# Projections of the first layer in another order, with its recurrence and attention taken in steps between their tiles

## The diff under test

The first layer's projections are taken as f, q, i, attention keys, attention queries, attention values, gate, where they were q and f, i, gate with attention queries and keys, attention values. The gate arithmetic, the ten recurrence steps, the norm of the recurrence's output and the ten attention steps stand in the programs of TensorE, VectorE and ScalarE between tiles of these projections. The recurrence's scratch moves to two slots beside the ring and to the attention's PSUM banks, the attention's result to a place of its own, and `out` takes its second half of input features first. At the start `mem` is loaded in quarters, ScalarE's queue loads the small vectors, `x` is transposed between the tiles of `mem_k0`, and the first norm comes one phase later. In `dve_heads`, which three later attention stages use too, a step's own probabilities come at its end, where those of the head before stood at the beginning. The buffers, the renamed semaphores and the recurrence's own lines, which keep their arithmetic, are left out here.

```diff
+        def mixed(k):
+
+            return ahl[:, k, :, :] if k < HH else fox_span[:, 0:3:2, k - HH, :]
...
-        add("in_qf", 8, std(A["w_in"], 0), act_ops)
+        add("in_f", 4, std(A["w_in"], HG), act_ops)
+        add("in_q", 4, std(A["w_in"], 0), act_ops)
         add("in_i", 2, full_source(A["w_in"], 2 * HG), act_ops, form="F", tpc=4, mats=full_mats)
-        add("in_gqk", 12, std(A["w_in"], 3 * HG), act_ops)
+        add("in_fk", 4, std(A["w_in"], 5 * HG), act_ops)
+        add("in_fq", 4, std(A["w_in"], 4 * HG), act_ops)
         add("in_v", 2, full_source(A["w_in"], 6 * HG), act_ops, form="F", tpc=4, mats=full_mats)
-        add("out", 8, std(A["w_out"], 0), act_ops)
+        add("in_g", 4, std(A["w_in"], 3 * HG), act_ops)
+        add("out", 8, std(A["w_out"], 0, (1, 0)), mixed, mats=turned_mats)
...
             for step in range(first, H.n + 2 if end is None else end):
-                probabilities(step - 1)
                 maxima(step)
...
+                output(step - 2)
+                probabilities(step)
...
+        T0, KD, B = ringscr[:, 0:SLOT], ringscr[:, SLOT:2 * SLOT], rflat[:, 6, :]
...
-            for j in range(2):
-                sp.dma_start(memtok[:, j, :], A["mem"][j * P:(j + 1) * P, :]).then_inc(mem_loaded, 16)
...
-            sp_phase(sp, "mem_k0")
-            for j in range(2):
-                sp.dma_start(xtok[:, j, :], A["x"][j * P:(j + 1) * P, :]).then_inc(x_loaded, 16)
+            for q in range(4):
+                for j in range(TT):
+                    sp.dma_start(memtok[:, j, q * 512:(q + 1) * 512],
+                                 A["mem"][j * P:(j + 1) * P, q * 512:(q + 1) * 512]).then_inc(mem_loaded[q], 16)
+            p = phases["mem_k0"]
+            for j in range(4):
+                src = p.source(j // 2, j % 2)
+                dst = raw[:, j, :].rearrange("p (t n) -> p t n", t=src.shape[1])
+                sp.dma_start(dst, src).then_inc(raw_loaded[j], 16)
+                if j % 2:
+                    sp.dma_start(xtok[:, j // 2, :], A["x"][j // 2 * P:(j // 2 + 1) * P, :]).then_inc(x_loaded, 16)
...
+            for g in range(8):
+                if g % 2 == 0:
+                    pe.wait_ge(mem_loaded[g // 2], 32)
+                transposes(memtok, g)
+            pe.wait_ge(mem_lo, 8)
+
+            def x_transposes(m):
+                if m == 0:
+                    return
+                if m == 1:
+                    pe.wait_ge(x_loaded, 32)
+                for g in range(3 * m - 3, min(3 * m, 8)):
+                    transposes(xtok, g)
+
+            pe_phase(pe, "mem_k0", between=x_transposes)
             pe.wait_ge(vec_loaded, 11 * 16)
             pe.wait_ge(x_ready, 5)
...
-            pe.wait_ge(mem_lo, 8)
-            pe_phase(pe, "mem_k0")
             pe.wait_ge(x_ready, 8)
+            pe_phase(pe, "mem_v0")
             pe_norm(pe, 0)
-            for n in ("mem_v0", "mem_k1", "mem_v1"):
+            for n in ("mem_k1", "mem_v1"):
                 pe_phase(pe, n)
-            pe_phase(pe, "in_qf", norm=0)
+            pe_phase(pe, "in_f", norm=0)
+            pe_phase(pe, "in_q")
...
-            for n in ("in_i", "in_gqk", "in_v"):
-                pe_phase(pe, n)
-
-            phase_over(pe, "in_v")
+            pe_phase(pe, "in_i")
...
                     last.then_inc(r_o, 1)
-            pe.wait_ge(fg_seq, 7)
-            pe_heads(pe, fox, 0, 4)
-            pe.wait_ge(r_attn, 1)
-            for step in range(HH + 2):
-                pe_heads(pe, fox, 4 + step, min(5 + step, HH + 2))
-                recur(step)
-            for b in range(4):
-                pe.wait_ge(r_sq, 2 * (b + 1))
-                pe.matmul(G[:, b, :], meanw[:, :], rflat[:, 1, b * 512:(b + 1) * 512], start=True, stop=True)\
-                    .then_inc(r_stat, 1)
-            pe_phase(pe, "out", halves=(((r_lo, 4),), ((f_lo, 1),)))
+
+            def beside_fk(m):
+                if m == 0:
+                    pe.wait_ge(r_attn, 1)
+                    pe.wait_ge(fg_seq, 1)
+                    left_wait(pe, phases["in_i"], 1)
+                recur(m)
+
+            def beside_fq(m):
+                if m < 2:
+                    recur(8 + m)
+                if m == 3:
+                    pe.wait_ge(r_oev, HH)
+                    for b in range(4):
+                        pe.wait_ge(r_sq, 2 * (b + 1))
+                        pe.matmul(XP[b], meanw[:, :], KE[:, b * 512:(b + 1) * 512], start=True, stop=True)\
+                            .then_inc(r_stat, 1)
+
+            def beside_v(m):
+                if m == 4:
+                    pe.wait_ge(r_ln, 4)
+                    pe.wait_ge(fg_seq, 7)
+                    left_wait(pe, phases["in_v"], 0)
+                if m >= 4:
+                    pe_heads(pe, fox, m - 4, m - 3)
+
+            def beside_g(m):
+                if m == 0:
+                    left_wait(pe, phases["in_v"], 1)
+                if m < 6:
+                    pe_heads(pe, fox, 4 + m, 5 + m)
+
+            pe_phase(pe, "in_fk", between=beside_fk)
+            pe_phase(pe, "in_fq", between=beside_fq)
+            pe_phase(pe, "in_v", between=beside_v)
+            pe_phase(pe, "in_g", between=beside_g)
+            pe_phase(pe, "out", halves=(((f_lo, 2),), ((r_lo, 4),)))
...
+                    (A["ln_b"], 0, 80, 32), (A["pool_scale"], 0, 112, 12), (A["conv_w"][0:2], 1, 0, 88),
...
+            for v, tile, r0, n in rows:
+                src = v.rearrange("a (r p) -> (a r) p", p=P)
+                act.dma_start(vrows[r0:r0 + n, tile, :], src).then_inc(vec_loaded, 16)
...
+            split(act, True, 0)
+            split(act, True, 1)
+
+            def x_copies(m):
+                for g in range(3 * m - 3, min(3 * m, 8)):
+                    if g >= 0:
+                        act.wait_ge(in_t, g + 9)
+                        act.activation(xres[:, 2 * g:2 * g + 2, :], blocks(XP[g % 4]), ACT.Copy).then_inc(x_ready, 1)
+
+            cut_phase(act, True, "mem_k0", no_evict, between=x_copies)
...
+            act_norm_scale(act, 0)
+            act_norm_out(act, 0, quarters=(0, 1))
             cut_phase(act, True, "mem_k1", no_evict)
-            act_norm_out(act, 0, quarters=(2, 4))
+            act_norm_out(act, 0, quarters=(1, 3))
             cut_phase(act, True, "mem_v1", no_evict)
+            act_norm_out(act, 0, quarters=(3, 4))
...
+            def beside_q(m):
+                if m == 0:
+                    phase_over(act, "in_f")
+                    act.activation(rflat[:, 1, :], rflat[:, 1, :], ACT.Sigmoid).then_inc(g_sig, 1)
+                if m == 2:
+                    act.wait_ge(g_seq, 1)
+                    act.activation(T0, rflat[:, 1, :], ACT.Ln).then_inc(g_act, 1)
+                if m == 5:
+                    act.wait_ge(g_seq, 10)
+                    act.activation(T0, B, ACT.Exp).then_inc(g_act, 1)
+
+            i_values = full_evict(act, "in_i", V_TOK)
+
+            def beside_i(m):
+                if m == 1:
+                    act.wait_ge(g_seq, 12)
+                    act.activation(T0, B, ACT.Exp, scale=-1.0).then_inc(g_act, 1)
+                if m == 3:
+                    act.wait_ge(g_seq, 14)
+                    act.activation(T0, T0, ACT.Exp).then_inc(g_act, 1)
...
+            def beside_fk(m):
+                if m == 0:
+                    act.wait_ge(r_attn, 1)
+                recur(m)
+
+            def beside_fq(m):
+                if m < 2:
...
+            def beside_v(m):
+                if m == 1:
+                    act.wait_ge(fg_seq, 2)
+                    act.activation(fe, fabs, ACT.Exp, scale=-1.0).then_inc(fg_act, 1)
+                    act.wait_ge(fg_act, 1)
+                    act.activation(fe, fe, ACT.Ln, bias=one1[:, 0:1]).then_inc(fg_act, 1)
+                if m >= 4:
+                    act_heads(act, fox, m - 4, m - 3)
+
+            def silu_g(c):
+                left_wait(act, phases["in_g"], c)
+                act.activation(GS[:, c * 512:(c + 1) * 512], GS[:, c * 512:(c + 1) * 512], ACT.Silu).then_inc(g_silu, 1)
+
+            def beside_g(m):
+                if m < 6:
+                    act_heads(act, fox, 4 + m, 5 + m)
+                if m == 3:
+                    act.wait_ge(s_tmp, 4)
+                    act.activation(fox_hi[:, 0:4, :], ablk[:, 32:36, :], ACT.Copy).then_inc(f_hi, 1)
+                if m == 4:
+                    silu_g(0)
+                    silu_g(1)
+                if m == 6:
+                    silu_g(2)
+                    act.wait_ge(s_tmp, HH)
+                    act.activation(fox_hi[:, 4:8, :], ablk[:, 36:40, :], ACT.Copy).then_inc(f_hi, 1)
...
+            cut_phase(act, True, "in_q", no_evict, between=beside_q)
...
+            cut_phase(act, True, "in_v", full_evict(act, "in_v", slot_tok(6, HG)), between=beside_v)
+            cut_phase(act, True, "in_g", no_evict, between=beside_g)
+            act.wait_ge(tile_used, phases["in_g"].end[0])
...
```

(181 more changed lines are left out.)

189 lines of the change are left out of this document (43 added, 146 removed).

## What the kernel has to compute

```python
h = rmsnorm(x, norm1_gain)
q_a, f_a, i_a, g_a, q_b, k_b, v_b, f_b = split(h @ w_in, ...)   # 1024 columns each, f_b: 8
# recurrence: 8 heads of 128, chunks of 64 tokens
f = lb + (1 - lb) * sigmoid(f_a); k = 1 - f; b = cumsum(log f) in each chunk
q_dec, k_dec, k_end = q_a * scale * exp(b), k * exp(-b), k * exp(b_last - b)
o = tril(q_dec @ k_dec.T) @ i_a + q_dec @ S;  S = exp(b_last) * S + k_end.T @ i_a
o_a = rms(o) * hgrn_norm_gain * silu(g_a)
# forgetting attention: 8 heads of 128, causal
c = cumsum(log_sigmoid(f_b + gate_bias))
o_b = softmax(q_b @ k_b.T * scale + c[q] - c[k]) @ v_b
x = x + concat([o_a, o_b]) @ w_out
```

## Baseline

| what | value |
|---|---|
| median of three runs | 2282.73 us (2278.54 to 2290.38) |
| the profiled execution | 2288.82 us, span 2286.6 us, mean granted TensorE clock 0.966 |
| TensorE busy | 2117.2 us, 93% of the span |
| VectorE busy | 1309.1 us, 57% |
| ScalarE busy | 878.3 us, 38% |
| chain that ended last | TensorE 90%, VectorE 5%, ScalarE 2%, issue 2%, SyncE's queue 1% |
| HBM | 162 GB/s over the span |

### Profiler output for the unedited kernel

One profiled execution on the slowest core, in us unless ns is written; L12 is line 12 of the kernel. 1 busy time (PEld: TensorE's weight loads), 2 busy tenths in 40 slices (PEclk: granted clock), 3 DMA queues, 4 the chain that ended last, 5 costly groups with the idle time before them and its releaser, 6 DMA issues.

```text
span 2286.6 us, 26781 instructions
## 1 busy us (share of the span) xinstructions
PE 2117.2 (93%) x11759; PEld 1832.9 (80%) x11759; DVE 1309.1 (57%) x1160; ACT 878.3 (38%) x771; POOL 31.0 (1%) x51
## 2 busy tenths in 40 slices
PE   6999999876979999999999997999697999999795
PEld 5888888675868888888888886888586788888684
DVE  3555455454666666556666556585665655455564
ACT  4343333434444444334444434332433333344431
POOL 1000000000000000000000000000000100000001
PEclk9999999988989999999999998999898999999997
DMA  7565565501535555776555575654353456555340
GB/s 243 184 211 176 184 186 187 179 1 58 189 123 184 185 188 158 191 209 194 187 188 180 156 190 162 186 171 147 118 187 121 147 186 185 163 148 157 102 146 37
DMA packets 397679, 371.32 MB, mean 162 GB/s; under 512 B 6303, under 2 KB 388060, under 8 KB 396284
## 3 DMA queue, kind: packets, MB, share of 16 engines
q1 hardware_dynamic: 396907, 365.35, 51.7%
q0 software_dynamic: 656, 4.26, 0.5%
HBM read 365.39 MB, written 4.19 MB: 162 GB/s over the span
## 4 chain that ended last, share of the span: by engine, by line
PE 90%; DVE 5%; issue 2%; ACT 2%; SPq 1%; DMA 0%; POOL 0%; POOLq 0%; DVEq 0%; ACTq 0%
PE G L348 50%; PE G L349 25%; PE G L359 3%; PE G L360 2%; PE SB L581 2%; PE G L354 1%; PE G L353 1%; PE G L355 1%; PE TB L479 1%; DVE xres L536 1%; PE OB L602 1%; DMA xtok<-in_x 0%; DVE hl_ring L302 0%; DVE arena L459 0%; DVE scr L368 0%
## 5 line engine op out<-in xcount | busy, mean ns | idle before, releaser
L348 PE MATMUL G<-ahl,hl_ring 128*128 128x512 f32 x4032 | 1434.6, 400 | 55.8 <-issue 48.9
L349 PE MATMUL G<-ahl,hl_ring 128*128 128x256 f32 x4032 | 1136.5, 282 | 0.0
L302 DVE TENSOR_TENSOR hl_ring<-raw,hl_ring 128x2048 fp32r<-128x2048 f32 (+2 forms) x372 | 787.4, 2121 | 578.9 <-ACT hl_ring L299 578.2
L299 ACT ACTIVATE hl_ring<-raw 128x2048 fp32r<-128x2048 f32 (+2 forms) x372 | 659.5, 1776 | 792.1 <-PE G L349 685.3
L348 PEld LDWEIGHTS G<-ahl,hl_ring 128*128 128x128 f32 x4032 | 763.5, 189 | 245.6 <-issue 55.2
L349 PEld LDWEIGHTS G<-ahl,hl_ring 128*128 128x128 f32 x4032 | 767.9, 190 | 0.0
L348 PE MATMUL G<-hhl,hl_ring 128*128 128x512 f32 x704 | 248.8, 399 | 0.0
L349 PE MATMUL G<-hhl,hl_ring 128*128 128x256 f32 x704 | 197.7, 281 | 0.0
L348 PEld LDWEIGHTS G<-hhl,hl_ring 128*128 128x128 f32 x704 | 132.3, 188 | 33.1
L349 PEld LDWEIGHTS G<-hhl,hl_ring 128*128 128x128 f32 x704 | 133.0, 189 | 0.0
L368 DVE TENSOR_REDUCE arena<-G 128x512 f32<-128x1024 f32 x64 | 78.3, 1223 | 71.4 <-PE G L349 63.2
(11 more groups left out here) (267 smaller groups left out, 1396.7 us busy)
## 6 DMA issues: line engine op xcount, KB each, us to landing
raw<-in_w_in SPq DMA_DIRECT2D x120, 1024.0 KB, 5.7
raw<-in_w_out SPq DMA_DIRECT2D x48, 1024.0 KB, 5.5
raw<-in_w_ffn_gate SPq DMA_DIRECT2D x44, 1024.0 KB, 5.1
raw<-in_w_ffn_up SPq DMA_DIRECT2D x44, 1024.0 KB, 5.2
raw<-in_w_ffn_down SPq DMA_DIRECT2D x64, 704.0 KB, 4.9
raw<-in_w_kv_shared SPq DMA_DIRECT2D x24, 1024.0 KB, 5.1
raw<-in_w_mem_kv SPq DMA_DIRECT2D x16, 1024.0 KB, 6.3
raw<-in_pool_w SPq DMA_DIRECT2D x12, 192.0 KB, 2.5
```

The lines of the kernel that those rows point to most:

```text
L299: eng.activation(hi[:, s, 0:size], raw[:, r, 0:size], ACT.Copy).then_inc(hi_ready, 1)
L302: eng.tensor_tensor(lo[:, s, 0:size], raw[:, r, 0:size], hi[:, s, 0:size].bitcast(F32), ALU.subtract).then_inc(lo_ready, 1)
L348: eng.matmul(G[:, bank, :], hi[:, s, w], xhl[:, k, :, :], start=st, stop=False)
L349: last = eng.matmul(G[:, bank, 0:TOK], lo[:, s, w], xhl[:, k, 0, :], start=False, stop=sp)
```

## On the chip

Faster: a run takes 2.7% less time than it did.

| what | before | after |
|---|---|---|
| median | 2286.56 us (4 runs, 2278.54 to 2293.02) | 2223.88 us (4 runs, 2212.17 to 2227.34) |
| ratio | | 0.9725, 95% interval 0.9694 to 0.9756 |
| the profiled execution, its span | 2288.82 us, 2286.6 us | 2226.08 us, 2224.1 us |
| mean granted TensorE clock | 0.966 | 0.972 |
| VectorE busy, ScalarE busy | 1309.1 us, 878.3 us | 1309.2 us, 879.0 us |

The account below looks back on a forecast made before the run. TensorE was taken to bound the kernel where the change acts, except in the 98.6 us stage before the output projection. 2282.7 - 48 - 2 - 7 + 4 gave about 2230 us, range 2219 to 2246.

Parts of the forecast that it names:

- The stage: Between last projection tile and output projection: dissolving it removes about 48 us of waiting and some 2 us of low clock.
- The rival: Some 35 slots between tiles: waits delay next splits, 2 us each, 70 us back, about 2296 us; chance of slower 0.03.
- The start: Kernel start: only mem needed, first tile near 21 us, 7 us less; 4 us allowed for chains not hidden.
- The turned attention order: Attention steps: same sequence wherever steps follow directly; nothing expected from it in the later interleaved stages.

## Looking back

### Why the prediction was right, and the term that failed

The main cause is shown: the separate stage of gates, recurrence and attention, 98.6 us long with TensorE busy for 58.4 of them at a mean clock of 0.82, is dissolved between projection tiles that keep TensorE busy at clock 1.00. The whole change takes the kernel to 0.9725 of the time before (0.9694 to 0.9756); with the new start and the turned attention order alone it is 0.9942 (0.9914 to 0.9970). The difference, some 50 us of the 62.7, is the projections' new order with the interleaving.

**The stage: 48 us of waiting and 2 us of low clock.** Right in mechanism and size. The stretch that holds it, from the forget gate's products to the norm behind the output projection, went from 419.0 to 366.0 us, 53.0 less. Not all of the 48 us was waiting, as the prediction has it: TensorE was idle for 98.6 - 58.4 = 40.2 us, and some 8 us was its own work at the low clock. Which waiting it was, the prediction left open. With the gate arithmetic gathered in one place and everything else interleaved, that stretch is 29 us longer and TensorE stands still for 26.0 us. With the recurrence steps gathered it is 12 us longer, and TensorE waits 7.5 us. With the attention steps gathered it is 9 us longer, and TensorE waits 6.1 us, since ten attention steps in a row are nearly all TensorE's own work, 3.4 us each. The three waits, each measured with the other two parts interleaved, make 39.6 us together, about the 40.2 us of the old stage. So most of the waiting lay in the element-wise chain between VectorE and ScalarE, and much less in the recurrence and the attention. The Trainium skill's page "Perfetto Trace Analysis", section "Optimization Strategy", says that stretches with different most-contended engines may gain from being interleaved; this case agrees, with 53.0 us.

**The rival: splits held up by waits inside the slots, 70 us given back.** It did not come. In the changed kernel TensorE waits for nothing from 150 us to the norm behind the output projection, and VectorE is busy for 9 to 15 of each 20 us there; a split made two tiles ahead hides chains of the length met here.

**The start: 7 us less, with 4 us set aside for places where waits are not hidden.** Right in its direction and, as far as traces show, in its size, though the pair of traces before and after hides it. The first weight tile begins at 20.2 us (21 predicted) and the first projection tile 6.0 us earlier than before, but at the forget gate's products only 0.3 us of it is left. That is in part pace: the trace before ran there at the faster of TensorE's two paces (last section) and the trace after at the slower. Among traces of one pace the stretch from the first projection tile to those products is longer with the new start by 3.9 to 4.2 us in four profiled kernels, where the granted clock fell behind a 2.1 us wait of TensorE, and by 2.3 to 2.4 us in two, where it stayed at 1.00 behind the same wait. The new start reaches those products 2.1 to 6.9 us earlier than the old one at the same pace; 7 - 4 = 3 were forecast. The prediction had named the first norm's last quarters as a place for the loss, and that was the place, though by a way it did not name: GpSimd clears the forget gate's weight buffers, 3.57 us, only when the norm is done, the next splits stand behind that, TensorE waits 2.1 us and its clock reads 0.77 from 140 to 145 us, just behind that wait. In the kernel before these clears ended 6.1 us behind the start of the first projection tile, and TensorE did not wait; now they end 9.0 us behind it. With the start put back as it was the kernel took 2222.35 us, ratio 0.9710 (0.9675 to 0.9746), no measurable difference, so that the start's gain is seen in traces alone. That it is the clearing that causes the wait was read from the chain of waits and not tried by itself.

**The turned attention order: nothing.** This step failed. It was argued that the sequence of VectorE's instructions is the same wherever steps follow directly, which holds, and that the later interleaved stages gain nothing, which does not hold in the second layer. There a slot ends with a tile's eviction and begins with a split, so a division by the sum moved from the beginning of one slot to the end of the slot before no longer waits behind them, and TensorE's transposes wait for that division: 10.0 us in the kernel before, 9.8 with the old order put back alone, 5.5 with the turned one. The part of the second layer between its last input tile and its output projection, where the pool product's tiles are short, takes 59.6 and 58.6 us with the old order and 53.9 to 54.8 in all six profiled kernels with the turned one. So some 4 to 5 us are shown. With the old order put back alone the kernel took 2234.81 us, ratio 0.9763 (0.9730 to 0.9797) against 0.9725, about 9 us more, but these intervals overlap. The rest of the second layer's 7.9 us and the third layer's 1.8 us are no shown effect of the change.

**The sum.** 53 us were forecast and 62.7 measured, inside the range given. Of the missing 10 us, 4 to 5 are the turned order's term, left at zero, and 3 lie in the stage's stretch (53.0 against 50). The rest is not explained by a run: the other gains of the second and third layers stand against a start that kept 0.3 us instead of 3 in this pair of traces. That misses on both sides partly cancel is luck.

### What to carry to other kernels

A stage in which two engines hand whole arrays to each other while the matrix engine idles is best cut up and laid between matrix tiles; first look which of its chains waits on others at all, since one that is mostly the matrix engine's own work gains little (6.1 us of waits in the attention steps here, against 26.0 in the gate arithmetic). Where slots stand between tiles, the place of an instruction at the end of one slot or the beginning of the next is not the same thing, though the sequence reads the same: whatever the tile puts between them is added to the wait. An earlier start pays in full only if what it pushes back, here a norm and the clearing of a buffer that shares its place, still ends before it is needed; here 2.3 to 4.2 of 6.0 us went that way.

### What the runs showed of the hardware that had not been expected

TensorE has two paces at a granted clock that reads 1.00 in both. Windows of 40 us, of the kernel before:

```profile
700.00:740.00 40.00, 40.00 (x228) 34.68 (x228) 25.42 (x24) 16.96 (x14) 0.00 (x0) 1.00 0.60 194
```

and of the kernel with the recurrence steps gathered, in the same feed-forward code:

```profile
700.00:740.00 40.00, 40.00 (x233) 35.28 (x232) 26.86 (x23) 17.54 (x15) 0.00 (x0) 1.00 0.59 187
```

228 matrix products against 233, 2.2% apart. It changes within a run: that kernel falls from 232 in the window from 1180 us to 229 in the one from 1220 us, and the kernel before had 233 from 130 to 170 us. Over the eight profiled kernels the feed-forward's stretch, the same code in all, took 757.5 to 770.1 us. That is why a difference of a few microseconds is read here from waits and from the stretch it lies in, and not from the total alone. What sets the pace was not tried.

The clock's fall in idle time was seen whole in the kernel with the gates gathered: without work TensorE was granted 0.74 in the first 10 us, 0.50 (the lower of its two levels, 1.2 GHz) in the next, 0.57 in the 10 us in which its products began again, and 1.00 behind them. The Trainium skill's page "TensorE: Matmul & The Clock Gate", section "Part 1: The HAM clock gate (the "warmup" mystery)", has half rate as the idle state. The 0.50 agrees. A shorter wait does not always bring a fall: behind the 2.1 us wait near the first projection tiles the clock read 0.66 to 0.77 in a window of 5 us in four of six profiled kernels and 1.00 in the other two, which at the same pace lost 1.5 us less there.
